# Order of ScalarE's first jobs, place of the decay products, and one transposed chunk fewer in a hybrid SSD and short-convolution trunk

## The edit

Four edits. The ACT job `tap` of tile 0 makes no high parts any more, and that of tile 1 makes them up to unit 4 (they were made up to unit 6 behind tile 0's tap); the units 5 and 6 follow at the next job that asks for them, `P` of tile 2, behind the step-size copies and the SiLU of tiles 0 and 1. `SCC` of block 0 stands ahead of `decay` in every engine's order. TensorE transposes 7 of the 8 chunks of a B tile, ScalarE copies 7, and `bt` holds 7. `c_row` lies in another place in SBUF, since `bt` is smaller.

```diff
--- before.py
+++ after.py
@@ -93,7 +93,7 @@
     between = {16: [("qT", 0)], 19: [("gate", 0)], 22: [("qT", 1)]}
     jobs = [("first", 0), ("lo", ("P", 2, 0)), ("tap", 0), ("tap", 1),
             ("dt", 0), ("conv", 0), ("conv", 1), ("P", 2), ("dtT", 0), ("Q", 2), ("T", 0),
-            ("tap", 2), ("C", 0), ("decay", 0), ("SCC", 0), ("hi", ("P", 3, 0)),
+            ("tap", 2), ("C", 0), ("SCC", 0), ("decay", 0), ("hi", ("P", 3, 0)),
             ("conv", 2), ("Z", 0), ("T", 1), ("SCX", 0)]
     for i in range(3, 3 * GROUPS - 1):
         g, r = divmod(i, 3)
@@ -189,7 +189,7 @@
     cv_at = top[0]
     cv = place("cv", [P, CV, SEQ])
     bt_at = top[0]
-    bt = place("bt", [P, CH, P])
+    bt = place("bt", [P, CH - 1, P])
     xw_at = top[0]
     xw = place("xw", [P, CH, GW])
 
@@ -202,7 +202,6 @@
     acc_g = place("acc_g", [P, D], at=xt_at + 24576)
     v_sc = place("v_sc", [P, KT, P], at=xt_at + 28672)
     h_f = place("h_f", [P, KT, P])
-    c_row = place("c_row", [1, D], at=bt_at)
     b_scale1 = place("b_scale1", [P, KT], at=xw_at + 7488)
     mod_at = top[0]
     wm = place("wm", [P, MOD_RING, D])
@@ -210,6 +209,7 @@
     bg_last = place("bg_last", [P, HALF], at=mod_at)
 
     small_at = top[0]
+    c_row = place("c_row", [1, D], at=small_at)
     e_s = place("e_s", [P, HPG, P])
     am_hi = place("am_hi", [P, HPG, P], F32R)
     y_g = place("y_g", [P, 2, GW])
@@ -552,7 +552,10 @@
                     a_.activation(cv[:, i % CV, :], pair[i % 2][:], ACT.Identity,
                                   bias=par[:, CONV_B + ct:CONV_B + ct + 1],
                                   scale=par[:, 4 * ct + 3:4 * ct + 4]).then_inc(tap_s, 1)
-                    split_hi(unit[job] - 1 + RING)
+                    if i == 1:
+                        split_hi(unit[job] + 2)
+                    elif i:
+                        split_hi(unit[job] - 1 + RING)
                 elif kind == "conv":
                     act.wait_ge(conv_s, 3 * (i + 1))
                     a_.activation(cv[:, i % CV, :], cv[:, i % CV, :], ACT.Silu).then_inc(silu_s, 1)
@@ -574,8 +577,10 @@
                         wait_t(act, tfill[("state", g - 1)])
                     a_.copy(b_own[:], cv[:, i % CV, OWN:SEQ]).then_inc(bo_s, 1)
                     for k in range(2):
+                        n_c = (4, 3)[k]
                         wait_t(act, t + k)
-                        a_.copy(bt[:, 4 * k:4 * k + 4, :], tb[(t + k) % 2][:].rearrange("p (c n) -> p c n", c=4)
+                        a_.copy(bt[:, 4 * k:4 * k + n_c, :],
+                                tb[(t + k) % 2][:, 0:P * n_c].rearrange("p (c n) -> p c n", c=n_c)
                                 ).then_inc(t_free[(t + k) % 2], 1)
                 elif kind == "C":
                     wait_o_read(act, o)
@@ -1184,7 +1189,7 @@
                     pe.wait_ge(silu_s, i + 1)
                     for h in range(2):
                         bank = t_bank(t + h)
-                        for c in range(4):
+                        for c in range(3 if h and tile_kind(i)[1] == 0 else 4):
                             last = tr(bank[:, P * c:P * (c + 1)],
                                       cv[:, i % CV, HALF * h + P * c:HALF * h + P * (c + 1)], ident[:])
                         last.then_inc(t_filled, 1)
```

## The program it belongs to

```python
u = layer_norm(x) * (1 + scale) + shift              # (1024, 1024), scale and shift from c @ w_mod
z, xbc, dt_raw, sc_b, sc_c, sc_x, sc_g = split(u @ w_in)
xbc = silu(causal_depthwise_conv(xbc, conv_ssm_w, conv_ssm_b))   # 4 taps; x 2048, B 1024, C 1024 channels
xs, bm, cm = split(xbc)
dt = softplus(dt_raw + dt_bias)                      # 32 heads
y = ssd_chunked_scan(xs * dt, dt * -exp(a_log), bm, cm) + d_skip * xs    # 8 groups, state 128
y_a = (group_rms_norm(y * silu(z)) * ssm_norm_w) @ w_branch_a
y_b = (silu(sc_g) * sc_b * causal_depthwise_conv(sc_c * sc_x, conv_sc_w)) @ w_branch_b
g_a, g_b = split(sigmoid(u @ w_gate + b_gate))
out = layer_norm(ALPHA * x + gate * ((g_a * y_a + g_b * y_b) @ w_out), ln_g, ln_b)
```

## The kernel as it stood

| | |
|---|---|
| time, median of 3 runs | 556.99 us (556.81 to 596.14) |
| profiled execution, own time | 552.09 us |
| its span, slowest core (core 3) | 550.1 us |
| spans of the 8 cores | 543.0 to 550.1 us |
| mean granted TensorE clock of the cores | 0.991 (core 3) to 0.997 |
| PE busy | 517.4 us (94%) |
| POOL, DVE, ACT busy | 299.1 (54%), 260.3 (47%), 230.7 us (42%) |

### One profiled run, no edit

One profiled execution on the slowest core, in us unless ns is written; L12 is line 12 of the kernel. 1 busy time (PEld: TensorE's weight loads), 2 busy tenths in 40 slices (PEclk: granted clock), 3 DMA queues, 4 the chain that ended last, 5 costly groups with the idle time before them and its releaser, 6 DMA issues.

```text
span 550.1 us, 6980 instructions; the slowest of 8 cores (543.0 to 550.1 us)
## 1 busy us (share of the span) xinstructions
PE 517.4 (94%) x2576; PEld 426.1 (77%) x2576; DVE 260.3 (47%) x402; ACT 230.7 (42%) x305; POOL 299.1 (54%) x428
## 2 busy tenths in 40 slices
PE   2299989999999999999999999999999999999994
PEld 0188669888888888888888888888878888887553
DVE  4898475152435065516424642465235417326525
ACT  0677495343256325534371436143624173253200
POOL 1565624656195767684690479046902685494411
PEclk9999997999999999999999999999999999999998
DMA  8998413725157432943661266134241443239692
GB/s 254 335 336 279 139 59 112 254 63 181 38 155 228 154 116 92 282 167 105 215 197 71 64 204 200 53 114 154 76 154 39 153 149 101 97 114 275 211 311 81
DMA packets 26340, 87.78 MB, mean 160 GB/s; under 512 B 2882, under 2 KB 3138, under 8 KB 26308
## 3 DMA queue, kind: packets, MB, share of 16 engines
q1 hardware_dynamic: 26308, 87.35, 49.5%
HBM read 86.81 MB, written 0.52 MB: 159 GB/s over the span
## 4 chain that ended last, share of the span: by engine, by line
PE 86%; DMA 6%; DVE 3%; ACT 1%; POOL 1%; issue 1%; SPq 1%; DVEq 0%; POOLq 0%; ACTq 0%
PE pair L1055 14%; PE pair L1057 14%; PE pair L1056 14%; PE ows L1198 8%; PE ows L1055 5%; PE ows L1056 5%; PE ows L1057 5%; PE tbs L1253 4%; PE tbs L1188 3%; PE pair L1116 3%; DMA raw_tail<-w_units 3%; PE ows L1080 3%; DMA xt<-x 2%; PE pair L1123 1%; PE tbs L1106 1%; PE tbs L1261 1%
## 5 line engine op out<-in xcount | busy, mean ns | idle before, releaser
L645 POOL TENSOR_TENSOR w_lo<-raw,w_hi 128x256 fp32r<-128x256 f32 x336 | 244.7, 764 | 179.7 <-ACT w_hi L491 179.4
L1055 PE MATMUL pair<-u,w_hi 128*128 128x512 f32 x352 | 139.7, 397 | 0.0
L1057 PE MATMUL pair<-u,w_lo 128*128 128x512 f32 x352 | 137.4, 390 | 0.0
L1056 PE MATMUL pair<-u,w_hi 128*128 128x512 f32 x352 | 137.3, 390 | 0.0
L854 DVE SCALAR_TENSOR_TENSOR cv<-pair,par,cv 128x1023 f32<-128x1023 f32 (+2 forms) x72 | 92.1, 1279 | 32.5 <-ACT cv L552 30.8
L491 ACT CAST w_hi<-raw 128x1024 fp32r<-128x1024 f32 x85 | 86.2, 1044 | 48.8 <-DMA raw<-w_units 48.8
L1057 PEld LDWEIGHTS pair<-u,w_lo 128*128 128x128 f32 x352 | 66.1, 188 | 14.0
L1056 PEld LDWEIGHTS pair<-u,w_hi 128*128 128x128 f32 x352 | 66.2, 188 | 13.4 <-issue 0.2
L1055 PEld LDWEIGHTS pair<-u,w_hi 128*128 128x128 f32 x352 | 66.2, 188 | 13.4 <-issue 0.2
L881 DVE TENSOR_TENSOR xw<-tbs,wdec 128x512 f32<-128x512 f32 x32 | 20.6, 686 | 96.8 <-PE tbs L1188 96.8
L558 ACT ACTIVATE cv<-cv 128x1024 f32<-128x1024 f32 x24 | 25.5, 1061 | 79.3 <-DVE cv L854 79.3
(11 more groups left out here) (179 smaller groups left out, 624.9 us busy)
## 6 DMA issues: line engine op xcount, KB each, us to landing
raw<-w_units SPq DMA_DIRECT2D x92, 512.0 KB, 3.9
w_win<-w_windows SPq DMA_DIRECT2D x24, 512.0 KB, 5.9
w_sc<-w_mod SPq DMA_DIRECT2D x16, 512.0 KB, 18.4
raw_tail<-w_units SPq DMA_DIRECT2D x12, 512.0 KB, 7.4
xt<-x SPq DMA_DIRECT2D x8, 512.0 KB, 9.2
wm<-w_mod_gate SPq DMA_DIRECT2D x8, 512.0 KB, 4.5
bg_row<-rows SPq DMA_DIRECT2D x3, 256.0 KB, 5.3
x_own<-x SPq DMA_DIRECT2D x1, 512.0 KB, 7.6
```

Source lines behind the costliest of these rows:

```text
L645: last = g_.tensor_tensor(lo_unit(n)[:, j, cs], raw_unit(n)[:, j, cs], hi_unit(n)[:, j, cs], ALU.subtract)
L1055: mm(bank, s_hi, m_hi, start=start, stop=False)
L1056: mm(bank, s_hi, m_lo, start=False, stop=False)
L1057: return mm(bank, s_lo, m_hi, start=False, stop=stop)
```

## On the chip

Change in run time: -0.96%.

| | before | after |
|---|---|---|
| median of 7 runs | 556.81 us | 549.29 us |
| ratio, 95% interval | | 0.9904 (0.9876 to 0.9933) |
| profiled execution, own time | 552.09 us | 552.28 us |
| its span, slowest core | 550.1 us (core 3) | 549.6 us (core 3) |
| spans of the 8 cores | 543.0 to 550.1 us | 542.5 to 549.6 us |

The kernel is faster by 1.0%: 0.0096 x 556.8 is 5.3 us, with 3.7 to 6.9 us inside the interval.

The account below looks back on a forecast made before the run. TensorE was taken to bound the kernel (94% busy). Terms 0.4 + 2.0 + 3.4 + 0.9 = 6.7 us on the slowest core, about 5 us for whichever core ends last, gave 552.0 us, range 549.0 to 555.5.

Parts of the forecast that it names:

- The step-size wait goes: TensorE's standstill between 70 and 82 us for ScalarE's copied step sizes goes: 0.4 us on the slowest core.
- The wait of 2.0 us for a_t goes: TensorE's wait ahead of the decay products goes: a_t at about 78 us, TensorE arriving near 81; 2.0 us.
- The clock drop goes: Granted clock averaging 0.57 over 82 to 90 us, right after the a_t wait, probably recovers: 3.4 us of full-speed work.
- The dropped chunk gives 0.9 us: One of eight transposes per group saved, all on TensorE: 0.11 us x 8 groups = 0.9 us.
- The postponed high parts do not delay Z's products: Low parts of Z's weights done near 75 us, some 8 us ahead of use; if late, about 560 us.
- The sum, 6.7 us on core 3 and about 5 on the slowest: Whole kernel: 0.4 + 2.0 + 3.4 + 0.9 = 6.7 us; other cores lose less, so the slowest falls about 5 us.

## Looking back

### Why the prediction was right, and where it missed

The prediction was 552.0 us, within 549.0 to 555.5, no change above 2%. Measured: 549.29 us, a ratio of 0.9904 (0.9876 to 0.9933). The direction came out as said, both waits went, and the total, about 5 us, is near; two of its terms were mis-sized. **The main cause is the order of ScalarE's and TensorE's work between 57 and 83 us: with both new orders and all chunks still transposed, the kernel has a ratio of 0.9922 (0.9909 to 0.9935) to before, about 4.3 us, while the dropped chunk alone gives 1.0003 (0.9982 to 1.0023).** The two orders cover for each other. With 7 chunks and SCC's product (one on the core's own rows that does not need the decay products) ahead of the decay products, but ScalarE's old order, the kernel took 551.09 us, ratio 0.9954; with ScalarE's new order but the decay products first it took 549.84 us in one execution; with both, 549.29 us.

- *The step-size wait goes (0.4 us on the slowest core, up to 1.8 on another).* Right. TensorE waited 0 to 1.75 us for ScalarE's copies of the step sizes before, and not at all after. With ScalarE's old order put back and all else kept, the waits were back on all eight cores (0.16 to 1.72 us).
- *The wait of 2.0 us for a_t goes, with slack, since a_t comes at about 78 us and TensorE at about 81.* The wait for a_t (the step sizes times the decay rates, which the decay products read) went, but this step was mis-sized. a_t was done at 81.2 us in an execution that was 1.7 us later, so 1.5 us later than forecast; the slack was 1.3 us, not 3. The forecast gave VectorE's operations their old lengths. In its new place the step-size chain runs beside GpSimd's low parts of the weight units 5 and 6, which the same change had postponed, and three operations took 1.02, 0.71 and 0.85 us and not 0.42, 0.29 and 0.43. With GpSimd held back until a_t was ready they took the old lengths, the chain was 1.43 us shorter, and TensorE did not wait even with the decay products ahead of SCC's. Without that hold it waited 0.44 us in this order. So it is the place of SCC that turns the stretched chain into no wait, and it is worth 0.7 us beside ScalarE's new order.
- *The clock drop goes, 3.4 us on the slowest core.* Right that it goes: in the profiled execution of after the clock is whole on all eight cores between 50 and 110 us, where three cores of before had a drop. Over all executions compared, none of the 56 core executions of after (8 in each execution) has a mean clock of 0.992 or lower, and none of the 40 with both orders and all chunks; the kernel before had 26 of 88, and with the chunk alone 32 of 88. These counts understate the drops, since five of the eight drops seen in traces left a mean of 0.993 or 0.994. The size, 3.4 us, was that of core 3 in one profiled execution (82 to 90 us at 0.57 of full speed), and not the usual one: seven of the eight drops cost 1.6 to 1.7 us each, as where TensorE needed 7.8 and not 6.2 us from the step-size transposes to tile 0's behind a step-size wait of 1.75 us. In 8 of 11 executions of before the slowest core was one with such a low mean clock. That the drop is a cost of its own, apart from the wait, is only partly shown: with the wait for a_t filled by useless products, low clocks were 12 of 88 against 25 of 104, but the time, ratio 0.9985 (0.9966 to 1.0003), does not tell it from no effect. The Trainium skill, "TensorE: Matmul & The Clock Gate", section "What's actually happening", says that the gate halves the clock after idleness and restores it after sustained work; the traces agree, with 0.57 over 8 us behind a wait of 2.0 us and 1.00 later, though not every wait of that length had a drop behind it.
- *The dropped chunk gives 0.9 us.* On TensorE's path, yes, if less: from tile 1's transposes to the last ones the median core takes 407.5 to 407.65 us with 8 chunks and 406.8 to 407.25 with 7, where seven groups at 0.11 us make 0.8. In the time it is not resolved: both orders with and without it have medians of 549.29 and 549.21 us. Some of it seems to be given back in the tail, from the last transposes to the end, where TensorE waits for the last weights' DMA (2.7 us on core 3 in the profiled execution after, 0.3 before); the tail is 47.3 us on average before and 48.1 after. That was read from traces, not tested, and two such waits (1.0 and 2.4 us) also stood in a kernel with all chunks.
- *The postponed high parts do not delay Z's products* (those that follow the decay and SCC products). Right: they were made at 70.4 to 72.4 us, the low parts from them were done at 77.6, and Z's products ran from 84.6 us without a wait.
- *The sum, 6.7 us on core 3 and about 5 on the slowest.* Near in the total, in part by luck. Over the 8 profiled cores, from the step-size transposes to tile 1's transposes the mean fell from 20.9 to 18.2 us, by 2.7: 1.55 of it is the wait for a_t, 0.8 the clock drops of three cores, 0.1 the transpose, and 0.2 stays unexplained. The step-size wait ahead fell by 0.5 and the part up to the last transposes by 0.2, while the tail, for which the forecast had no term, rose by 0.8: 2.6 us in all on the mean core. Over all executions compared, the slowest core took 551.5 us on average before (in the comparison of the experiments) and 547.6 us after, by 3.9 us less, and the mean core 548.2 and 544.8. So the drop on the slowest core was put too high, and the chunk at more than the time shows.

The Trainium skill, "SBUF — State Buffer", section "SBUF: two separate sides", says that VectorE with two SBUF inputs and a GpSimd operation that reads SBUF share a pair of ports, which one holds for its whole instruction while the other is blocked. The trace agrees: beside GpSimd's subtractions (0.77 us each), the two VectorE operations with an input in PSUM kept 0.42 us, and a later one with both inputs in SBUF took 1.02. One of the three that stretched, from 0.29 to 0.71 us, has only one input, in SBUF.

### What to carry to other kernels

When a job is moved in one engine's order, read what will run on the other engines at its new time, and not only its length at the old one: here the step-size chain arrived beside postponed GpSimd work and grew by 1.4 us. An independent product put ahead of the one that waits (SCC ahead of the decay products) is cheap cover for such a miss. Count a TensorE wait of about 2 us at more than its length: here a clock drop stood behind 8 of 15 waits of 1.6 to 2.1 us and mostly cost another 1.6 us, and where all cores must finish, the core that has it is often the slowest. Take the size of such a drop from several cores and not from the one where it is largest.

### What was not expected of the hardware

- VectorE's operations on two SBUF inputs stretched by 0.4 to 0.6 us beside GpSimd's subtractions (0.42 to 1.02, 0.43 to 0.85 us), and a `TENSOR_SCALAR` with its one input in SBUF from 0.29 to 0.71 us, while the same form just ahead of it kept 0.30; those with a PSUM input did not stretch. The lengths are the same within 0.02 us on all eight cores.
- The clock drop is not a fixed answer to a wait. Over the profiled executions of the kernel before and of those with the dropped chunk alone, with ScalarE's old order put back and with the wait for a_t filled: behind a step-size wait of 1.6 to 1.9 us the clock dropped in 5 of 5 cases; behind a wait for a_t of 1.9 to 2.1 us in 3 of 10, once for so long that it cost 3.3 us; behind a wait of 1.53 us or less in none. Why waits of like length differ so in the two places is open.
